# A 2-layer hybrid model on one core: the RWKV-7 recurrence with two chunks stacked on the partitions

## The chip, the core and the metric

The kernel runs as one launch on one core of a Trainium2 chip. TensorE (PE) multiplies and writes PSUM, which has 8 banks of 512 f32 for each of 128 partitions. VectorE (DVE) and ScalarE (ACT) read PSUM and SBUF, GpSimd (POOL) works on SBUF, SyncE (SP) issues DMAs. The engines run at their own pace and wait for each other through semaphores that the kernel sets by hand. The metric is the device time in microseconds (us); the kernel before has a median of 2312.39 us over 3 runs (2309.02 to 2317.84).

## The reference

A sequence of 512 tokens with 1024 channels passes a first block (stick-breaking attention beside a Mamba-2 scan), an RWKV-7 time mix, a gated feed-forward layer, a sparse attention and a second feed-forward layer, all in f32. The change concerns the RWKV-7 recurrence alone: 16 heads, each with a state of 64 values by 64 keys, over 512 steps.

```python
def _wkv7_step(state, inp):
    r_t, w_t, k_t, v_t, a_t, b_t = inp
    sa = jnp.einsum('bhvk,bhk->bhv', state, a_t)
    state = (state * w_t[:, :, None, :] + sa[..., None] * b_t[:, :, None, :]
             + v_t[..., None] * k_t[:, :, None, :])
    y = jnp.einsum('bhvk,bhk->bhv', state, r_t)
    return state, y
```

## The kernel before, in words

The stage (lines 1734 to 2029) computes the steps in 8 chunks of 64 tokens (LC, NCH). Activations lie with channels on the partitions: a tile of 128 partitions holds a pair of heads, 64 channels each, and there are 8 such pairs `p`. The stage before has put the decays into r, k, a and b, which lie in `rt`, `kt`, `at_`, `bt`. Within a chunk everything is a product of 64x64 blocks. With the Gram matrices of a and b (A·B), a and k (A·K), r and b, r and k, masked to earlier tokens, the chunk's output needs the inverse of I - A·B, which is triangular. It is built by doubling: first the blocks of two tokens, then in 5 levels (LEVELS) blocks of 4 to 64. `G_` holds the inverse so far, `GT_` its transpose; a level makes Q from A·B and `G_`, masks it, and adds G·Q to `G_` and the transposed product to `GT_`.

The eight chunks are taken in four pairs (`i`), and a chunk's carried part is done while the next pair's inverse is built. PE's order for a pair is `all_grams` (six calls of `gram`, then v, k and b of both chunks turned to tokens on partitions by products with an identity, `turn`), then for each level `q_level` and `g_level`, each for both chunks (`x`). After each of these halves of a level one step of the carried chunks 2i-2 and 2i-1 is placed: `make_w` (a·S + A·K·V), `make_u` (the inverse times W), `make_y` (the output: S, V and U, three products for each of 16 heads), `make_s` (the state's increment: two products for each head). All products of the stage are 64x64 blocks with 64 columns, with `half` the 64 rows and `side` the 64 columns of the array used; `corners` chooses which. VectorE takes every bank: `take_gram` masks, `take_q` masks, `take_g` adds twice, and in `carry` it copies W and U and updates the state. Pool adds the identity to the first blocks and masks their transposed form. ScalarE copies the turned tensors and Y. A product in f32 is two instruction pairs, each a weight load and a multiply.

No loop here is a loop on the chip: every product is an instruction of its own in PE's stream. SyncE's `stream` loads weights for other stages; its ring is full through this one.

Of the kernel before, what the change touches and what calls it, by code (L numbers as in the profile page):

```python
# [13 lines left out]
P = 128  # L14
T = 512
# [92 lines left out]
def program(nc, A, out, stop=None, dump=None):  # L108
# [23 lines left out]
    with ctx:  # L132
        F = [sb(f"act{i}", [P, KT, T]) for i in range(5)]
# [1369 lines left out]
        r, kx, v, xx, xm, a_, sig, tmp = F[1:9]  # L1503
# [125 lines left out]
        with nc.Block() as block:  # L1629
# [106 lines left out]
        with_b = [flat(sig)[:, i * 1024:(i + 1) * 1024] for i in range(4)]  # L1736
        with_k = [flat(tmp)[:, i * 1024:(i + 1) * 1024] for i in range(4)]
        GT_ = [aux[:, i * T:(i + 1) * T] for i in range(4)]
        G_ = [aux[:, 2048:2560], aux[:, 2560:3072]]
        Q_ = [aux[:, 3072:3584], late[:, 0:T]]  # L1740
        W_, U_, S_ = late[:, T:2 * T], stat[:, 0, :], stat[:, 1, :]
        names = ["grams", "gram_moved", "start_made", "q_made", "q_moved", "gn_made", "g_made", "g_moved", "gt_moved",
                 "turned", "turned_moved", "w_made", "w_moved", "u_made", "u_moved", "y_made", "y_moved", "s_made", "s_moved"]
        (grams, gram_moved, start_made, q_made, q_moved, gn_made, g_made, g_moved, gt_moved, turned, turned_moved, w_made, w_moved,
         u_made, u_moved, y_made, y_moved, s_made, s_moved) = (sem("wkv_" + n) for n in names)
        s_zero = sem("wkv_state_zeroed")
        with nc.Block() as block:
            @block.vector
            def _(dve):
                nc.vector.memset(S_, 0.0).then_inc(s_zero, 1)  # L1750
        HALVES = (slice(0, HD), slice(HD, P))
        by_pair = lambda t: t.rearrange("p (h l) -> p h l", h=8)
        over_pairs = lambda m: m.unsqueeze(1).to_broadcast([P, 8, m.shape[1]])
        pair_cols = lambda p, w=HD: slice(p * w, (p + 1) * w)
        SAME, CROSS = tuple(zip(HALVES, HALVES)), tuple(zip(HALVES, HALVES[::-1]))
        corners = lambda p: CROSS if p % 2 else SAME
        place = lambda p: pair_cols(p % 2 * 4 + p // 2)
        by_parity = lambda t: t.rearrange("p (b a l) -> p b a l", b=2, a=4)
        part_of = lambda bank: PS[:, bank:bank + 2, 0:T // 2].rearrange("p b (a l) -> p b a l", a=4)
        into = lambda p, side, bank: PS[side, bank + p % 2, p // 2 * HD:(p // 2 + 1) * HD]  # L1760
        Q_BANK, G_BANK, GT_BANK, W_BANK = (0, 2), (4, 2), (0, 4), 6
        over_parity = lambda m: m.unsqueeze(1).unsqueeze(1).to_broadcast([P, 2, 4, HD])
        ident64 = mat("ident64")[:, 0:HD]
        first_mask, first_mask_t = mat("first64")[:, 0:HD], mat("first64")[:, HD:P]
        pair_mask = lambda l: mat(f"pairs64_{(l - 1) // 2}")[:, (l - 1) % 2 * HD:((l - 1) % 2 + 1) * HD]

# [5 lines left out]

        with nc.Block() as block:
            @block.tensor
            def _(pe):
                def gram(c, bank, left, rights):
                    n = len(rights)
                    for p in range(8):
                        for j, right in enumerate(rights):
                            for half in HALVES:  # L1780
                                at0 = p * n + j if n == 2 else p % 2 * 4 + p // 2
                                dst = PS[half, bank + at0 // 8, at0 % 8 * LC:(at0 % 8 + 1) * LC]
                                mm = nc.tensor.matmul(dst, of_head(left, p, half, c), of_head(right, p, half, c), start=True, stop=True)
                    mm.then_inc(grams, 1)

                def turn(c, n, t):
                    i = 3 * c + n
                    if i >= 2:
                        pe.wait_ge(turned_moved, i - 1)
                    for p in range(8):  # L1790
                        for half in HALVES:
                            mm = nc.tensor.matmul(PS[half, 6 + i % 2, pair_cols(p)], of_head(t, p, half, c), ident64[half, :], start=True, stop=True)
                    mm.then_inc(turned, 1)

                def all_grams(i):
                    a, b = 2 * i, 2 * i + 1
                    if i:
                        pe.wait_ge(gt_moved, 10 * i)
                    gram(a, 4, at_, (bt,))
                    gram(a, 0, bt, (at_, rt))  # L1800
                    gram(b, 5, at_, (bt,))
                    gram(b, 2, bt, (at_, rt))
                    pe.wait_ge(gram_moved, 6 * i + 2)
                    gram(a, 0, kt, (at_, rt))
                    pe.wait_ge(gram_moved, 6 * i + 4)
                    gram(b, 2, kt, (at_, rt))
                    if i:
                        pe.wait_ge(y_moved, 2 * i - 2)
                        pe.wait_ge(s_moved, 4 * i - 4)
                    for c in (a, b):  # L1810
                        for n, t in enumerate((v, kt, bt)):
                            turn(c, n, t)

                def q_level(i, l):
                    for x in range(2):
                        if l == 1:
                            pe.wait_ge(start_made, 10 * i + 5 * x + 1)
                            pe.wait_ge(gram_moved, 6 * i + 5 + x)
                        else:
                            pe.wait_ge(g_moved, 8 * i + 2 * (l - 2) + x + 1)  # L1820
                            if x == 0:
                                pe.wait_ge(gt_moved, 10 * i + 2 * (l - 2) + 1)
                        c = 2 * i + x
                        nt = with_b[c % 4].rearrange("p (h w) -> p h w", h=8)
                        for p in range(8):
                            for half, side in corners(p):
                                mm = nc.tensor.matmul(into(p, side, Q_BANK[x]), nt[half, p, 0:LC], G_[x][half, place(p)], start=True, stop=True)
                        mm.then_inc(q_made, 1)

                def g_level(i, l):  # L1830
                    for x in range(2):
                        c = 2 * i + x
                        pe.wait_ge(q_moved, 10 * i + 2 * (l - 1) + x + 1)
                        if l == 1:
                            pe.wait_ge(gram_moved, 6 * i + 6)
                            pe.wait_ge(start_made, 10 * i + 5 * x + 5)
                        else:
                            pe.wait_ge(gt_moved, 10 * i + 2 * (l - 2) + x + 1)
                        if x == 0 and (i or l > 1):
                            pe.wait_ge(gt_moved, 10 * i + 2 * (l - 1))  # L1840
# [7 lines left out]
                        elif x == 1:  # L1848
                            pe.wait_ge(gt_moved, 10 * i + 2 * (l - 1))
# [838 lines left out]
```

## Time and profile before

| | before |
|---|---|
| median of 3 runs | 2312.39 us (2309.02 to 2317.84) |
| span of the profiled execution (first to last instruction) | 2300.0 us; its own device time beside it is not listed |
| PE busy | 2098.2 us (91%), 16054 multiplies |
| VectorE busy | 1301.8 us (57%) |
| ScalarE busy | 775.1 us (34%) |
| Pool busy | 268.3 us (12%) |
| mean granted TensorE clock | 0.965 of full |

The page's shares are means over the whole span, of which the stage of the change is a tenth. Its own windows, waits and timelines stand below. A busy PE is not a PE at its peak: a multiply's recorded time overlaps that of its neighbours, so what a group of them costs is read from where the next group starts.

### The profile page before, as it was taken

Reading aid. Unit: us, or ns where it says so; the run is one execution under the profiler, and the core shown is the slowest. Engines: PE = TensorE matmul, PEld = TensorE weight load, DVE = VectorE, ACT = ScalarE, POOL = GpSimd, SP = SyncE. Lnnn points to the kernel's source line nnn. Section 1 sums busy time; section 2 is a strip of 40 time slices with the busy share of each in tenths; the row PEclk is TensorE's granted clock in tenths of the full one; section 3 lists DMA queues with packets and bytes.
Section 4 is the critical chain, followed back from the end, with each engine's and each line's share of the span. In section 5 each row is a group of like instructions: output and inputs, shape, how many; then the busy total and the mean of one; then the engine's idle time right before and its main releaser. Section 6 shows DMA issues by size and latency. Waiting matters only on the chain. (4 is left out here: it accounts for less than half of the span.)

```text
span 2300.0 us, 37004 instructions
## 1 busy us (share of the span) xinstructions
PE 2098.2 (91%) x16054; PEld 1604.0 (70%) x16054; DVE 1301.8 (57%) x1837; ACT 775.1 (34%) x1119; POOL 268.3 (12%) x204
## 2 busy tenths in 40 slices
PE   7998989999979956888899999999958999999998
PEld 3885867887858716878466888886525666888885
DVE  2335756666454586555447676634395447676534
ACT  3434654444223350000224222322335634222322
POOL 0000003334400031111320000000005300000000
PEclk9997999999989988999989999999988999999999
DMA  7232002212313200000111333332310022333331
GB/s 281 92 101 75 1 10 80 67 56 73 101 55 113 79 18 3 4 4 4 37 55 64 92 101 94 99 92 80 99 62 1 1 74 64 93 100 95 98 93 45
DMA packets 47042, 158.63 MB, mean 69 GB/s; under 512 B 5328, under 2 KB 7504, under 8 KB 46880
## 3 DMA queue, kind: packets, MB, share of 16 engines
q1 hardware_dynamic: 45296, 151.84, 20.7%
q10 hardware_dynamic: 1584, 4.43, 0.6%
q8 instruction: 127, 2.08, 0.4%
q14 instruction: 35, 0.29, 0.0%
HBM read 154.10 MB, written 2.14 MB: 68 GB/s over the span
## 5 line engine op out<-in xcount | busy, mean ns | idle before, releaser
L947 PE MATMUL banks<-up_x_high,up_w_high 128*128 128x512 f32 x1056 | 412.2, 390 | 8.5 <-DVE up_w_low L941 3.9
L948 PE MATMUL banks<-up_x_low,up_w_high 128*128 128x512 f32 x1056 | 411.6, 390 | 0.0
L949 PE MATMUL banks<-up_x_high,up_w_low 128*128 128x512 f32 x1056 | 411.5, 390 | 0.0
L941 DVE TENSOR_TENSOR up_w_low<-weight_ring,up_w_high 128x1024 fp32r<-128x1024 f32 x132 | 161.6, 1226 | 269.4 <-ACT up_w_high L936 269.4
L936 ACT CAST up_w_high<-weight_ring 128x1024 fp32r<-128x1024 f32 x132 | 138.3, 1049 | 365.3 <-PE banks L949 340.7
L947 PEld LDWEIGHTS banks<-up_x_high,up_w_high 128*128 128x128 f32 x1056 | 198.5, 188 | 53.7 <-issue 11.6
L949 PEld LDWEIGHTS banks<-up_x_high,up_w_low 128*128 128x128 f32 x1056 | 198.6, 188 | 41.5
L948 PEld LDWEIGHTS banks<-up_x_low,up_w_high 128*128 128x128 f32 x1056 | 198.6, 188 | 40.9
L1483 POOL TENSOR_TENSOR hproj_w_low<-weight_ring,hproj_w_high 128x1024 fp32r<-128x1024 f32 x43 | 106.0, 2466 | 505.6 <-ACT hproj_w_high L1283 505.6
L1002 DVE SCALAR_TENSOR_TENSOR act<-banks,cols,act 128x511 f32<-128x511 f32 (+1 forms) x176 | 131.8, 749 | 6.3
L1158 PE MATMUL banks<-hproj_x_high,hproj_w_high 128*128 128x512 f32 x224 | 90.0, 402 | 5.1 <-DVE hproj_x_low L1434 3.4
L395 PE MATMUL banks<-rkv_x_high,rkv_w_high 128*128 128x512 f32 x192 | 75.7, 394 | 13.7 <-DVE rkv_x_low L457 13.5
L1159 PE MATMUL banks<-hproj_x_low,hproj_w_high 128*128 128x512 f32 x224 | 88.0, 393 | 0.0
L1160 PE MATMUL banks<-hproj_x_high,hproj_w_low 128*128 128x512 f32 x224 | 87.9, 392 | 0.0
L1044 ACT ACTIVATE act<-act 128x512 f32<-128x512 f32 x44 | 27.8, 632 | 159.2 <-DVE act L1002 159.2
L1283 ACT CAST hproj_w_high<-weight_ring 128x1024 fp32r<-128x1024 f32 x44 | 46.0, 1047 | 93.0 <-PE banks L1266 54.5
L419 DVE TENSOR_TENSOR qkv_w_low<-weight_ring,qkv_w_high 128x1024 fp32r<-128x1024 f32 x24 | 29.4, 1225 | 82.4 <-ACT qkv_w_high L415 82.4
L396 PE MATMUL banks<-rkv_x_low,rkv_w_high 128*128 128x512 f32 x192 | 75.4, 393 | 0.0
L397 PE MATMUL banks<-rkv_x_high,rkv_w_low 128*128 128x512 f32 x192 | 75.3, 392 | 0.0
L999 DVE TENSOR_SCALAR act<-banks,cols 128x512 f32<-128x512 f32 x88 | 70.8, 805 | 0.0
L419 DVE TENSOR_TENSOR rkv_w_low<-weight_ring,rkv_w_high 128x1024 fp32r<-128x1024 f32 x24 | 29.3, 1225 | 61.3 <-ACT rkv_w_high L415 61.3
L2485 PE MATMUL banks<-stat,act 128*128 128x128 f32 (+3 forms) x96 | 33.0, 492 | 33.8 <-PEq L2253 26.8
(474 smaller groups left out, 4241.0 us busy)
## 6 DMA issues: line engine op xcount, KB each, us to landing
weight_ring<-in_up SPq DMA_DIRECT2D x88, 512.0 KB, 3.6
weight_ring<-in_down SPq DMA_DIRECT2D x44, 512.0 KB, 3.6
weight_ring<-in_w_ada SPq DMA_DIRECT2D x24, 512.0 KB, 5.6
weight_ring<-in_w_rkv SPq DMA_DIRECT2D x24, 512.0 KB, 3.3
weight_ring<-in_w_in SPq DMA_DIRECT2D x20, 512.0 KB, 3.4
weight_ring<-in_w_out SPq DMA_DIRECT2D x16, 512.0 KB, 3.3
weight_ring<-in_w_q SPq DMA_DIRECT2D x8, 512.0 KB, 4.5
weight_ring<-in_w_k SPq DMA_DIRECT2D x8, 512.0 KB, 3.4
```

Of the source, the lines that this page charges most:

```text
L395: nc.tensor.matmul(PS[:, n, :], high, x_high[:, s % 2, :], start=k == 0, stop=False)
L396: nc.tensor.matmul(PS[:, n, :], high, x_low[:, s % 2, :], start=False, stop=False)
L936: nc.scalar.copy(w_high[:, n % 2, :], ring[:, i % RING, :]).then_inc(wh_made, 1)
L941: nc.vector.tensor_tensor(w_low[:, n % 2, :], ring[:, i % RING, :], w_high[:, n % 2, :].bitcast(f32), ALU.subtract).then_inc(wl_made, 1)
L947: nc.tensor.matmul(PS[:, bank, :], high, x_high[:, k, :], start=start, stop=False)
L948: nc.tensor.matmul(PS[:, bank, :], high, x_low[:, k, :], start=False, stop=False)
L949: return nc.tensor.matmul(PS[:, bank, :], low, x_high[:, k, :], start=False, stop=stop)
L1002: nc.vector.scalar_tensor_tensor(out=dst(n)[:, j:], in0=PS[:, n % 4, 0:T - j], scalar=w_col(n, taps - 1 - j), in1=dst(n)[:, j:], op0=ALU.m ...
L1158: nc.tensor.matmul(PS[:, bank, :], high, x_high[:, k, :], start=k == 0, stop=False)
L1159: nc.tensor.matmul(PS[:, bank, :], high, x_low[:, k, :], start=False, stop=False)
L1160: return nc.tensor.matmul(PS[:, bank, :], low, x_high[:, k, :], start=False, stop=k == 7)
L1483: nc.gpsimd.tensor_tensor(w_low[:, t % 2, :], ring[:, (first + 1 + t) % RING, :], w_high[:, t % 2, :].bitcast(f32), ALU.subtract).then_inc ...
```

## The change

Two chunks of a pair now share the partitions: for a head, one chunk's 64 tokens are on partitions 0 to 63 and the other's on 64 to 127. One call of `gram` multiplies k or b with a and r at once, 128 columns, which is why the five activation tensors become one (`both`) and two of them change places: a and r are then one operand with a step. The results stay in `table[c % 4]`, which has b's Gram blocks on one half of the partitions and k's on the other; V and U are later written over the A·K and A·B blocks there, so that Y and the state's increment each need one product of 128 rows where they had two of 64. Turns are transposes of 128x128, eight for each tensor; `GT_` is no longer computed beside `G_` by products but by transposing it on PE (`t_level`) and copying it on ScalarE (`take_t`), through one bank (`T_BANK`). The first blocks come from Pool alone (`start`: four masked quarters and an identity), in transposed form, and PE transposes them (`start_level`). Three of the eight carried steps move ahead of the levels, and one is placed after each level. A·K·V gets its own product, which ScalarE copies to W (`take_ak`) and VectorE adds a·S to. U is taken half by VectorE and half by ScalarE.

```diff
-F = [sb(f"act{i}", [P, KT, T]) for i in range(5)]
+both = sb("act", [P, 5, KT, T])
+F = [both[:, i] for i in range(5)]
...
-r, kx, v, xx, xm, a_, sig, tmp = F[1:9]
+r, kx, v, xm, xx, a_, sig, tmp = F[1:9]
...
+table = [(sig, tmp)[i // 2][:, i % 2 * 4:i % 2 * 4 + 4, :].rearrange("p a b -> p (a b)").rearrange("p (j t w) -> p j t w", j=2, t=8) for i in range(4)]
...
+T_BANK, AK_BANK, LAST_BANK = 4, 5, (4, 5)
...
+def at_and_rt(p, half, c):
+  return both[half, 1:5:3, p, c * LC:(c + 1) * LC][:, ::-1, :]
...
+    def gram(i, x, e):
+      c = 2 * i + e
+      if i or x:
+        pe.wait_ge(gram_moved, 4 * i + 2 * x + e - 1)
       for p in range(8):
+        for t, half in ((bt, HALVES[1 - e]), (kt, HALVES[e])):
+          dst = PS[half, 2 * e + p // 4, p % 4 * P:(p % 4 + 1) * P]
+          mm = nc.tensor.matmul(dst, of_head(t, p, HALVES[x], c), at_and_rt(p, HALVES[x], c), start=True, stop=True)
       mm.then_inc(grams, 1)
+    def turn(i, n, t):
+      if i or n:
+        pe.wait_ge(turned_moved, (0, 1, 3)[n] + 5 * i)
+      if n == 0 and i:
+        pe.wait_ge(last_moved, 2 * i)
+        pe.wait_ge(ak_moved, 2 * i - 1)
       for p in range(8):
+        mm = nc.tensor.transpose(PS[:, 4 + p // 4, p % 4 * P:(p % 4 + 1) * P], pair_of(t, i)[:, p, :], mat("ident"))
       mm.then_inc(turned, 1)
+    def start_level(i, x):
+      pe.wait_ge(start_made, 2 * i + x + 1)
+      if x == 0:
+        pe.wait_ge(turned_moved, 5 * i + 5)
+      else:
+        pe.wait_ge(t_moved, 10 * i + 1)
+      for m in range(4):
+        mm = nc.tensor.transpose(PS[:, T_BANK, m * P:(m + 1) * P], GT_[i % 2][x][:, m * P:(m + 1) * P], mat("ident"))
+      mm.then_inc(t_made, 1)
+    def q_level(i, l, x):
+      if l == 1:
+        pe.wait_ge(t_moved, 10 * i + x + 1)
+      else:
+        pe.wait_ge(g_moved, 8 * i + 2 * (l - 2) + x + 1)
+      for p in range(8):
+        for u in range(2):
+          nt = table[(2 * i + 1 - u) % 4]
+          mm = nc.tensor.matmul(PS[HALVES[p % 2], 2 * x + u, tile_cols(p // 2)], nt[HALVES[u], x, p, 0:LC], G_[x][HALVES[u], tile_cols(p)],
+                     start=True, stop=True)
+      mm.then_inc(q_made, 1)
+    def g_level(i, l, x):
+      pe.wait_ge(q_moved, 10 * i + 2 * (l - 1) + x + 1)
+      if l > 1:
+        pe.wait_ge(t_moved, 10 * i + 2 * (l - 1) + x + 1)
+      for p in range(8):
+        for u in range(2):
+          side, at0 = HALVES[p % 2], place(p // 2, u)
+          mm = nc.tensor.matmul(PS[HALVES[u], 2 * x + p % 2, T // 2 + p // 2 * HD:T // 2 + (p // 2 + 1) * HD], GT_[i % 2][x][side, at0], Q_[x][side, at0],
+                     start=True, stop=True)
+      mm.then_inc(g_made, 1)
+    def t_level(i, l, x):
+      pe.wait_ge(g_moved, 8 * i + 2 * (l - 1) + x + 1)
+      if x:
+        pe.wait_ge(t_moved, 10 * i + 2 * l + 1)
+      for m in range(4):
+        mm = nc.tensor.transpose(PS[:, T_BANK, m * P:(m + 1) * P], G_[x][:, m * P:(m + 1) * P], mat("ident"))
+      mm.then_inc(t_made, 1)
+    def last_level(i, x):
+      pe.wait_ge(q_moved, 10 * i + 9 + x)
+      pe.wait_ge(t_moved, 10 * i + 10)
+      if x:
+        pe.wait_ge(ak_moved, 2 * i)
+      for p in range(8):
+        for u in range(2):
+          side, at0 = HALVES[p % 2], place(p // 2, u)
+          mm = nc.tensor.matmul(PS[side, LAST_BANK[x], at0], Q_[x][side, at0], GT_[i % 2][x][side, at0], start=True, stop=True)
+      mm.then_inc(last_made, 1)
...
     def make_y(c):
+      pe.wait_ge(u_moved_act, c + 1)
+      pe.wait_ge(u_moved_dve, c + 1)
+      pe.wait_ge(v_put, c + 1)
       for p in range(8):
         for half in HALVES:
+          nc.tensor.matmul(PS[half, 7, tile_cols(p)], S_[half, tile_cols(p)], of_head(rt, p, half, c), start=True, stop=False)
+        for x, half in enumerate(HALVES):
+          mm = nc.tensor.matmul(PS[half, 7, tile_cols(p)], table[c % 4][:, x, p, 0:LC], table[c % 4][:, x, p, LC:P], start=False, stop=True)
       mm.then_inc(y_made, 1)
     def make_s(c):
       for p in range(8):
+        for x, half in enumerate(HALVES):
+          mm = nc.tensor.matmul(PS[half, 6, tile_cols(p)], keys(c)[:, p, x * HD:(x + 1) * HD], table[c % 4][:, x, p, 0:LC], start=True, stop=True)
       mm.then_inc(s_made, 1)
...
+    for i in range(NCH // 2):
+      if i:
+        make_ak(2 * i - 2)
+      gram(i, 0, 0)
+      gram(i, 0, 1)
+      carry(i, 0)
+      turn(i, 0, v)
+      gram(i, 1, 0)
+      gram(i, 1, 1)
+      carry(i, 1)
+      turn(i, 1, kt)
+      turn(i, 2, bt)
+      carry(i, 2)
+      start_level(i, 0)
+      start_level(i, 1)
       for l in range(1, LEVELS + 1):
+        for x in range(2):
+          q_level(i, l, x)
+        if l < LEVELS:
+          for x in range(2):
+            g_level(i, l, x)
+          if l == 1 and i:
+            make_ak(2 * i - 1)
+          carry(i, 2 + l)
+          for x in range(2):
+            t_level(i, l, x)
+        else:
+          carry(i, 7)
+          for x in range(2):
+            last_level(i, x)
+    make_ak(NCH - 2)
+    for step in range(8):
+      if step == 1:
+        make_ak(NCH - 1)
+      carry(NCH // 2, step)
...
+    def start(i, x):
+      if i:
+        pool.wait_ge(u_made, 2 * i - 2)
+      for q in range(2):
+        for u in range(2):
+          pool.wait_ge(gram_moved, 4 * i + 2 * x + 2 - u)
+          if q or u:
+            pool.wait_ge(start_part, 8 * i + 4 * x + 2 * q + u)
+          elif x:
+            pool.wait_ge(start_made, 2 * i + 1)
+          elif i:
+            pool.wait_ge(v_put, 2 * i - 1)
+          dst = by_row_half(GT_[i % 2][x])[HALVES[q], u]
+          src = table[(2 * i + 1 - u) % 4][HALVES[u], x].rearrange("p (m q) w -> p m q w", q=2)[:, :, q, 0:LC]
+          nc.gpsimd.tensor_tensor(dst, src, over(first_mask_t[HALVES[u], :], 4), ALU.mult).then_inc(start_part, 1)
+      pool.wait_ge(start_part, 8 * i + 4 * x + 4)
+      nc.gpsimd.tensor_tensor(by_pair(GT_[i % 2][x]), by_pair(GT_[i % 2][x]), over(ident64, 8), ALU.add).then_inc(start_made, 1)
+    def put_v(c):
+      half = HALVES[c % 2]
+      pool.wait_ge(ak_made, c + 1)
+      pool.wait_ge(turned_moved, 5 * (c // 2) + 1)
+      pool.wait_ge(start_made, min(c + 2 + c % 2 * 1, NCH))
       if c:
+        pool.wait_ge(v_put, c)
+      nc.gpsimd.tensor_copy(table[c % 4][half, :, :, 0:LC], pair_of(v, c // 2)[half].rearrange("p t (x w) -> p x t w", x=2)).then_inc(v_put, 1)
...
+    def take_t(i, l, x):
+      act.wait_ge(t_made, 10 * i + 2 * l + x + 1)
+      nc.scalar.copy(GT_[i % 2][x] if l else G_[x], PS[:, T_BANK, :]).then_inc(t_moved, 1)
+    def take_ak(c):
+      act.wait_ge(ak_made, c + 1)
+      if c:
+        act.wait_ge(u_made, c)
+      nc.scalar.copy(W_, PS[:, AK_BANK, :]).then_inc(ak_moved, 1)
```

## Rows read from the trace of the kernel before

**Rows 1.** Timeline of TensorE, the stage's two ends (start, us, engine, line, operation, tiles, count, idle before).

```profile
878.67 2.18 PE L1783 MATMUL banks<-w_out_act 64*64 64x64 f32 x36 [21.57 <-PEq L1747]
...
1111.55 7.11 PE L2054 MATMUL banks<-act,squares 128*128 128x512 f32 x16 [0.94 <-PEq L1773]
```

**Rows 2.** Windows of the stage: from:to, us, busy of each engine, clock, DMA.

```profile
878.00:895.00 17.00, 16.33 (x522) 16.36 (x526) 6.53 (x7) 2.92 (x5) 9.65 (x12) 0.90 0.02 4
921.00:937.00 16.00, 16.00 (x586) 16.00 (x590) 6.61 (x7) 3.51 (x6) 9.66 (x12) 1.00 0.01 4
937.00:979.00 42.00, 32.39 (x1344) 30.61 (x1339) 22.93 (x36) 1.17 (x2) 0.00 (x0) 1.00 0.02 4
1095.00:1111.50 16.50, 10.79 (x404) 9.97 (x394) 4.19 (x7) 1.17 (x2) 0.00 (x0) 1.00 0.01 3
```

**Rows 3.** Timeline of VectorE, a Q product and the ends of pairs.

```profile
906.85 0.69 DVE L1942 TENSOR_TENSOR aux<-banks,squares 128x512 f32<-128x512 f32 x1 [0.87 <-PE banks L1827]
...
920.14 0.69 DVE L1954 TENSOR_TENSOR aux<-banks,aux 128x512 f32<-128x512 f32 x1 [0.24 <-PE banks L1852]
...
936.58 0.69 DVE L1942 TENSOR_TENSOR aux<-banks,squares 128x512 f32<-128x512 f32 x1 [4.88 <-PE banks L1827]
...
978.35 0.69 DVE L1954 TENSOR_TENSOR aux<-banks,aux 128x512 f32<-128x512 f32 x1 [0.24 <-PE banks L1852]
```

**Rows 4.** DMA queues in 878 to 1111.5: kind: packets, MB, share.

```profile
q8 instruction: 60, 0.98, 1.8%
```

**Rows 5.** Waits of TensorE in the stage: releaser, us in total, times, longest.

```profile
PE banks L1852 <- issue: 8.5, 12, 1.3
...
PE banks L1895 <- issue: 0.4, 1, 0.4
```

**Rows 6.** Timeline of TensorE, in the levels of the first pair.

```profile
902.33 0.62 PE L1844 MATMUL banks<-aux 64*64 64x64 f32 x25 [0.66 <-issue]
...
906.13 1.14 PE L1827 MATMUL banks<-aux,rkv_act 64*64 64x64 f32 x58 [0.79 <-issue]
907.60 0.69 PE L1844 MATMUL banks<-aux 64*64 64x64 f32 x32 [0.32 <-DVE aux L1942]
908.11 1.04 PE L1852 MATMUL banks<-aux 64*64 64x64 f32 x30
```

**Rows 7.** Timeline of TensorE, products of an earlier stage in two column halves.

```profile
445.19 0.39 PE L1212 MATMUL banks<-ssd_wide,act 128*64 128x128 f32 x4
445.41 0.39 PE L1214 MATMUL banks<-ssd_wide,act 128*64 128x128 f32 x4
```

**Rows 8.** Timeline of TensorE, transposes and two products of a later stage.

```profile
1773.32 1.15 PE L2494 MATMUL banks<-squares,act 128*128 128x128 f32 x9
1774.39 0.64 PE L2512 MATMUL banks<-aux,ffn_act 128*64 128x512 f32 x1
...
1774.87 0.59 PE L2512 MATMUL banks<-aux,ffn_act 128*64 128x512 f32 x1
```

**Rows 9.** Groups of instructions in the stage, VectorE: busy us, mean ns, idle.

```profile
L1932 DVE TENSOR_TENSOR rkv_act<-banks,squares 128x1024 f32<-128x1024 f32 x16 | 19.6, 1224 | 14.2 <-PE banks L1783 14.2
```

**Rows 10.** Groups of instructions, ScalarE, of the whole span.

```profile
L2580 ACT COPY act<-banks 128x1280 f32<-128x1280 f32 x8 | 9.8, 1227 | 4.3 <-PE banks L2494 4.2
...
L2016 ACT COPY act<-banks 128x512 f32<-128x512 f32 x16 | 9.4, 585 | 112.9 <-PE banks L1792 112.9
```

**Rows 11.** Groups of instructions, Pool, of the whole span.

```profile
L1483 POOL TENSOR_TENSOR hproj_w_low<-weight_ring,hproj_w_high 128x1024 fp32r<-128x1024 f32 x43 | 106.0, 2466 | 505.6 <-ACT hproj_w_high L1283 505.6
...
L1996 POOL TENSOR_TENSOR aux<-aux,squares 128x512 f32<-128x512 f32 x8 | 10.1, 1267 | 150.4 <-DVE aux L1927 150.1
...
L2009 POOL TENSOR_TENSOR aux<-aux,squares 64x256 f32<-64x256 f32 x8 | 5.8, 721 | 0.6
```

**Rows 12.** Timeline of TensorE, the stage ahead: a product after an idle stretch.

```profile
832.86 3.80 PE L1571 MATMUL banks<-aux 16*128 16x512 f32 x16 [5.87 <-DVE aux L1696]
```

**Rows 13.** Windows, two microseconds of that product, the clock third from the end.

```profile
834.00:836.00 2.00, 2.00 (x16) 0.58 (x8) 1.03 (x2) 1.99 (x3) 0.00 (x0) 0.50 0.00 0
```

More of the change, by code:

```diff
@@ L1793, in turn @@
                     mm.then_inc(turned, 1)
[L1795 to L1828, printed above, removed]
@@ new lines, in make_ak @@
+                def make_ak(c):
+                    half = HALVES[c % 2]
+                    if c % 2:
+                        pe.wait_ge(ak_moved, c)
+                    else:
+                        pe.wait_ge(last_moved, c + 2)
+                    if c == 6:
+                        pe.wait_ge(turned_moved, 20)
+                    for p in range(8):
+                        for x in range(2):
+                            mm = nc.tensor.matmul(PS[HALVES[p % 2], AK_BANK, x * (T // 2) + p // 2 * HD:x * (T // 2) + (p // 2 + 1) * HD],
+                                                  table[c % 4][half, x, p, 0:LC], pair_of(v, c // 2)[half, p, x * HD:(x + 1) * HD], start=True, stop=True)
+                    mm.then_inc(ak_made, 1)
@@ L2007, in _ @@
-                    pool.wait_ge(start_made, 5 * c + 3)
-                    for half, side in CROSS:
-                        nc.gpsimd.tensor_tensor(of_parity(GT_[c % 4], 1)[side], of_parity(Q_[x], 1)[half], over_four(ident64)[half], ALU.add).then_inc(start_made, 1)
+                        put_v(2 * i - 2)
+                    start(i, 0)
+                    start(i, 1)
+                    if i:
+                        put_v(2 * i - 1)
+                put_v(NCH - 2)
+                put_v(NCH - 1)
@@ new lines, in _ @@
+                for i in range(NCH // 2):
+                    if i:
+                        take_ak(2 * i - 2)
+                    take_turned(i, 0)
+                    carry(i, 1)
+                    take_turned(i, 1)
+                    take_turned(i, 2)
+                    carry(i, 2)
+                    take_t(i, 0, 0)
+                    take_t(i, 0, 1)
+                    for l in range(1, LEVELS):
+                        if l == 1 and i:
+                            take_ak(2 * i - 1)
+                        carry(i, 2 + l)
+                        for x in range(2):
+                            take_t(i, l, x)
+                    carry(i, 7)
@@ L2029, in program @@
+                take_ak(NCH - 2)
+                for step in range(8):
+                    if step == 1:
+                        carry(NCH // 2, step)
+                        take_ak(NCH - 1)
+                    else:
+                        carry(NCH // 2, step)
+        give_up(9)
         checkpoint("wkv", ALL(r))
```

279 lines of the change are left out of this document (112 added, 167 removed).

## Prediction

> **What bounds the kernel now.** The change lies in one stage, so the stage was read before the page's totals. The timeline of TensorE gives its ends: the first Gram product starts at 878.67 and the next stage's first product at 1111.55 [rows 1], so the stage takes 232.9 us of the span. The windows [rows 2] show who is busy: PE almost wholly while the Gram products and turns run (16.33 of 17.0, then 16.00 of 16.0), 32.4 of 42 in the levels with the carried chunk; VectorE is next with 22.9 of 42. The timeline of VectorE [rows 3] gives the period: a pair of chunks ends at 920.83, the next at 979.04, so 58.2 us; from one pair's end to the next pair's first Q product taken (936.58) 15.75 us.
>
> Within the levels PE is not held by VectorE alone. Nine lines of PE idle on "issue", 23.1 us in 32 stalls; the first and the last of them stand in [rows 5]. The queue table says what comes in meanwhile: 60 instruction packets, 0.98 MB, so 16 KB each [rows 4], one per 3.9 us. A stall ends at 902.33, the next at 906.13, 3.80 us and some 128 load-and-multiply pairs later [rows 6]. Sixteen f32 products of 64 columns are 32 pairs: in four quadrants they start 16 ns apart (0.51 us for 32), in two 28 ns apart (0.93) [rows 6]; 128 pairs at 28 ns are 3.6 us. So both paces come to the rate at which instructions arrive, and the stage (7680 pairs, 60 packets) is bound by PE's instruction stream.
>
> **The change, part by part.** *Instructions.* Per pair of chunks there were 960 products: Gram 160, turns 96, Q 160, G 128, transposed G 160, carried chunks 256. Now 576 products and 64 transposes of one pair each: Gram 64, Q 160, G 128, last level 32, A·K·V 32, W 32, U 32, Y 64, S 32. That is 1216 pairs for 1920, 38 packets for 60, at 3.8 us 144 us: the stream no longer binds, and the 23.1 us of stalls go. What is late next is the chain from engine to engine, and I sum that.
>
> *Prices.* A Gram product now streams 128 columns, beside its neighbour in the other column half; in the nearest rows four such instructions take 0.22 us with both halves going [rows 7], so a call of 32 pairs costs 1.76 (3.5 if the halves took turns, which those rows exclude for full rows). A 128x128 transpose is 0.11 (nine in 1.15 with 0.27 for the last) [rows 8]. VectorE: 0.69 alone, 1.22 for 1024 columns [rows 3, 9]. ScalarE: 0.58 for 512; between that and 1.22 for 1280, 1.01 for 1024, two in a row 1.92 [rows 10]. Pool: 0.72 a quarter of the masking, 1.27 the identity, so with a hand-over each about 4.6 us per half; the copy of v is bounded by 1.27 and 2.47, and I take the upper [rows 11]. From VectorE's end (907.54) to PE's start (907.60) is 0.06 [rows 3, 6], used for all hand-overs; a product is seen 0.17 after its share of the pace.
>
> *A change of tile shape* is what the stage did not have and now has: full-array transposes between 64x64 products, and in Y, for each of eight head pairs, two 64x64 products with the state and two of 128 rows with the table, so 16 changes per Y. The nearest rows go from 128*128 to 128*64: the last transpose is through at 1774.31, the next load starts at 1774.39, and its product's successor follows after 0.48, where 512 columns take 0.43 [rows 8]. So 0.08 idle plus 0.05 for a weight load that nothing hides, 0.13 to 0.14; before a 128-column load I take 0.20. Ends: 0 (this pair of shapes may mix freely) and 0.33 (a product's whole flight, 0.22 [rows 6], and a 0.11 load). I take 0.14, the row. Y then costs 16 x (0.107 + 0.14) = 4.0 us, where streaming alone is 1.87 and the old Y was 96 pairs at 29 ns, 2.8. The Trainium skill (TensorEngine Tiling, Key Properties) says that changing the tiling mode, as against the tile, drains TensorE. No run here shows 64x64 beside 128x64, but by that rule the change of shape inside Y is a drain too, and without it the first rival below holds.
>
> *Front of a pair* (0 is the last add of the pair before). PE: A·K·V 0.93, two Grams 3.52, W 0.51, change 0.20 and turn of v 0.87, change 0.14 and two Grams 3.52, U 0.93, change 0.20 and turn of k 0.87; seen at 12.0. ScalarE copies two halves, 1.92: 14.0. All three turns share banks 4 and 5, so the turn of b waits, and is seen at 15.1; its two copies end at 17.1. PE meanwhile makes Y from 15.1 to 19.2, longer than that cover. Then the first start transpose (seen at 20.0), its copy (20.6), the second, which waits for the one transpose bank (21.2). First Q product at 21.3, against about 15.6 before. Pool ends its second half near 16 (last Gram taken 11.4, plus 4.6), so the masking is hidden by Y; if Y were 1.87 it would still be (16.9). Its copy of v stands ahead of the masking in its queue, waits for A·K·V (1.2) and is through at 3.7, before the first Gram that the masking needs is taken (6.0).
>
> *A level.* Q 0.69, VectorE 0.69, G 0.69, VectorE 0.69, transpose 0.72, copy 0.58, second transpose 0.55, six hand-overs of 0.06, leaving the transposes 0.09: 5.1 us; the other half fits between. The next Q needs only the first add, but stands behind both transposes in PE's order, and the second waits for ScalarE to empty bank 4. With the carried steps, which come on PE before the transposes: level 1 (A·K·V and S) 6.7, level 2 (W) 5.3, level 3 (U) 5.6 as ScalarE copies U first, level 4 (Y and its copy) 8.7, level 5 (S, last product and add) 5.0: 31.3.
>
> So a pair is 21.3 + 31.3 = 52.6 (58.2 before). The first pair has no carried chunk and the cold start that it has now: 18.0 + 4 x 5.06 + 4.2 = 42.4 (920.83 - 878.67 = 42.2). The two chunks left over: W 2.5 with its add, U 2.1, Y 4.2, S and state 2.5, W 1.5, U 1.9, Y 4.2, copy and barrier 0.9: 19.8 (16.5 before). Stage: 42.4 + 3 x 52.6 + 19.8 = 220.0 against 232.9, 12.9 less. One tensor for five, the exchanged places of two of them and the spare cost no instruction; the weight ring moves nothing in this stage [rows 4], so nothing follows. The profiled span is 2300.0, 12.4 below the median of 2312.39 (runs 2309 to 2318), which I take as what lies around it: span 2287, time **2299**.
>
> **Rivals.** *Shapes mix freely*: every change costs nothing. Y is 1.87 and ends inside ScalarE's cover, the front shrinks to 18.6, the levels to 6.45, 4.95, 5.5, 6.45 and 4.85, a pair to 46.8, the first pair to 40.6, the end to 15: 196; with some 3 us of stalls left, where a packet's 128 pairs would run in under 3.8 us, 199, so **2278**. For it: quadrants of different rows and columns go at once [rows 6, 7]. Against: [rows 8].
>
> *The clock falls.* Before a product of an earlier stage PE sat idle 5.87 us, and the clock there is 0.50 of full, 1.2 of 2.4 GHz [rows 12, 13]; in the present end of the stage it is busy 10.8 of 16.5 and keeps 1.00 [rows 2]. Now, from the end of U to Y, some 4 us hold two turns and two waits only. At half speed Y's streaming gains 1.9, transposes and the first level 2.5: 4.4 x 3, and 2 in the first pair, +15: **2314**, no difference to measure. The Trainium skill (TensorE: Matmul & The Clock Gate, Part 4) says that transposes do not count as activity for the clock as products do. By it those 4 us are idle, and the time is this rival's; no run here has transposes alone for so long.
>
> *Changes of shape cost a whole flight*: 0.33 each. The path holds about 128 of them in eight Ys and 50 elsewhere, less what ScalarE covers: 155 that count (220 = 199 + 155 x 0.135). From 0.22 each the stage is slower than now; at 0.33 it is 250, +17: **2329**. Its place is Y, at both ends of the pair. For it: 128 back-to-back changes leave nothing to overlap the flight. Against: 0.08 idle in [rows 8].
>
> **Chances.** Forecast 0.50, free shapes 0.25, clock 0.13, dear changes 0.12. The forecast's own range is 2291 to 2307 (a change at 0.09 to 0.18). The range to hold 8 in 10 reaches from the free shapes, 2275, to 2318. A measurement here can tell some 0.5%, 11.6 us, from no change: faster is below 2300.8, which is all of the free shapes and a little over half of the forecast, 0.53; slower the dear changes, 0.12; the rest 0.35.
>
> **What would show it.** Instruction packets near 38 and PE's idle on issue near 0. Y's products spread over 4.0 us, with steps of about 0.25 us each for its sixteen segments (right), over 1.9 (free), or over 6 (dear). A level without carried work of 5.1 us, whose second transpose waits for ScalarE. The first Q product 21 us after the last add, with PE, not Pool, released last. A granted clock below 1.00 inside the stage is the second rival. I am wrong at the root if Gram calls take 3.5 us, or if PE still stalls on issue every 3.8 us.

## The result, and the profile after

The changed kernel takes 2319.81 us (median of 14 runs, 2317.00 to 2326.74), the one before 2309.36 in as many runs beside it (2303.52 to 2317.84): ratio 1.0053, 95% interval 1.0042 to 1.0064. It is slower, by 10 us between the medians and by 12 by the ratio. Forecast were 2299 and a range up to 2318: the sign is wrong, and the time lies 2 us above the range.

The profiled execution has a span of 2318.8 us (2300.0 before). Its stage ends are read from the timeline of TensorE, as in [rows 1], and the ends of the pairs (the last add) from that of VectorE, as in [rows 3]; columns as there.

```profile
879.16 0.44 PE L1791 MATMUL banks<-act,w_out_act 64*64 64x128 f32 x1 [21.57 <-PEq L1751]
...
1126.43 10.13 PE L2154 MATMUL banks<-act,squares 128*128 128x512 f32 x16 [0.94 <-PEq L1781]
```

```profile
907.46 0.69 DVE L1969 TENSOR_TENSOR aux<-banks,squares 128x512 f32<-128x512 f32 x1 [11.01 <-PE banks L1822]
...
931.02 0.69 DVE L1983 TENSOR_TENSOR aux<-banks,aux 128x512 f32<-128x512 f32 x1 [0.24 <-PE banks L1853]
...
953.65 0.69 DVE L1969 TENSOR_TENSOR aux<-banks,squares 128x512 f32<-128x512 f32 x1 [10.05 <-PE banks L1822]
...
988.28 1.34 DVE L1983 TENSOR_TENSOR aux<-banks,aux 128x512 f32<-128x512 f32 x2
...
1041.66 1.34 DVE L1983 TENSOR_TENSOR aux<-banks,aux 128x512 f32<-128x512 f32 x2
...
1099.54 1.34 DVE L1983 TENSOR_TENSOR aux<-banks,aux 128x512 f32<-128x512 f32 x2
```

The stage takes 1126.43 - 879.16 = 247.3 us, where 220.0 were forecast and 232.9 were taken before. Cut at the last adds (931.71, 989.62, 1043.00, 1100.88):

| part | forecast | after | over | e9, at full clock but for two short falls |
|---|---|---|---|---|
| first pair | 42.4 | 52.6 | 10.1 | 46.3, with 4.1 of added products |
| pair 1 | 52.6 | 57.9 | 5.3 | 54.4 |
| pair 2 | 52.6 | 53.4 | 0.8 | 53.5 |
| pair 3 | 52.6 | 57.9 | 5.3 | 54.0 |
| end | 19.8 | 25.6 | 5.8 | 21.7 |
| stage | 220.0 | 247.3 | 27.3 | 229.9 |

Pair 2 shows that the schedule is nearly the one forecast; pairs 1 and 3 hold the same work and are 4.5 us longer. The windows of the changed kernel say what differs (columns as in [rows 2]; the clock is third from the end).

```profile
881.00:893.00 12.00, 12.00 (x104) 11.34 (x102) 3.64 (x3) 1.01 (x1) 4.15 (x5) 0.50 0.00 0
913.00:928.00 15.00, 11.01 (x424) 8.94 (x419) 7.74 (x12) 3.52 (x7) 0.00 (x0) 1.00 0.01 3
932.00:942.00 10.00, 10.00 (x224) 9.77 (x221) 4.63 (x5) 1.60 (x2) 4.68 (x6) 1.00 0.01 3
932.00:954.00 22.00, 19.05 (x376) 16.76 (x376) 6.54 (x7) 7.96 (x10) 9.37 (x11) 1.00 0.01 2
978.00:985.00 7.00, 6.23 (x86) 4.71 (x88) 0.06 (x1) 1.76 (x3) 0.00 (x0) 0.50 0.01 2
1012.00:1056.00 44.00, 37.51 (x1088) 32.90 (x1080) 22.92 (x32) 9.73 (x16) 7.70 (x9) 1.00 0.01 3
1058.00:1070.00 12.00, 11.23 (x143) 8.18 (x145) 0.72 (x2) 3.77 (x5) 0.95 (x1) 0.50 0.01 2
1110.00:1132.00 22.00, 17.84 (x175) 12.16 (x176) 8.30 (x9) 1.75 (x3) 5.55 (x1) 0.50 0.17 43
```

The clock is 0.50 of full (1.2 of 2.4 GHz) in four stretches: the first pair's front, level 4 of pair 1, the front of pair 3, and the end with what follows it. PE need not be idle for that: it is busy 12.00 of 12.0 us in the first row. In level 4 and in the end the fall comes within a Y, 0.8 and 2.8 us after its start (975.5 and 1108.6), with PE busy. Before, it was 1.00 in the whole stage but for its first 3 us (0.90 as the mean of the first 17 [rows 2]). Over all 14 runs the mean clock is 0.942 to 0.952, and 0.960 to 0.964 in the runs of the kernel before that stand beside the experiments.

What the change was to remove is gone: the instruction packets and the stalls on issue, against [rows 4, 5].

```profile
q8 instruction: 38, 0.62, 1.0%
```

```profile
PE banks L1842 <- ACT aux L2083: 12.3, 16, 0.8
...
PE banks L1833 <- issue: 1.7, 3, 1.0
```

38 packets were forecast for 60, 38 came; "issue" fell from 23.1 us to 1.7. The longest waits are now the second transposes for ScalarE (L1842, 16 of 0.77), as forecast. A Y at full clock, and one of its steps at half (timeline of TensorE):

```profile
947.74 0.33 PE L1896 MATMUL banks<-act,stat 64*64 64x64 f32 x4
948.00 0.34 PE L1898 MATMUL banks<-rkv_act 128*64 128x64 f32 x4
...
950.64 0.34 PE L1898 MATMUL banks<-rkv_act 128*64 128x64 f32 x4
950.90 0.66 PE L1811 MATMUL banks<-squares,aux 128*128 128x128 f32 x4
...
978.38 0.48 PE L1896 MATMUL banks<-act,stat 64*64 64x64 f32 x4
978.79 0.48 PE L1898 MATMUL banks<-rkv_act 128*64 128x64 f32 x4
```

Eleven steps from 947.74 to 950.64 are 0.264 each, so a Y of sixteen is 4.2 us (946.69 to 950.90; forecast 0.247 and 4.0); at half clock a step is 0.41 and a Y 6.6.

Of the 18.8 us that the span grew, 0.5 lie ahead of the stage, 14.4 in it, and 1.3 behind: the sixteen products of L2154 start at 0.50 and take 10.13 where L2054 took 7.11, and the group after them (L2160) starts 11.8 us after the first instead of 10.5. The other 2.6 are in no stage of the change and within what runs of one kernel differ by.

### The profile page after: what moved, and what is told of

Same layout as the page of the kernel before. It is cut to its first block and busy times, and to the rows that moved or that the text cites. A ratio compares the mean times of both kernels' runs of the same rounds, so it can differ in the third digit from the quotient of the medians.

```text
span 2318.8 us, 31425 instructions
## 1 busy us (share of the span) xinstructions
PE 2117.4 (91%) x13270; PEld 1597.2 (69%) x13270; DVE 1277.7 (55%) x1797; ACT 814.2 (35%) x1171; POOL 268.8 (12%) x204
## 5 line engine op out<-in xcount | busy, mean ns | idle before, releaser
L1969 DVE TENSOR_TENSOR aux<-banks,squares 128x512 f32<-128x512 f32 x20 | 13.8, 692 | 90.0 <-PE banks L1822 90.0
```

## The experiments

The theory after the result (A): the schedule is as forecast and the granted clock is the miss. Its rivals: the new shapes and the longer chain are slow at any clock; the clock falls, but for another reason than the one named. Ratios are to the kernel before on the same chip in the same job, where its median was 2302.03 (e1 to e4), 2305.77 (e5 to e8), 2305.65 (e9 to e11) and 2305.90 (e12); it was 2309.36 where the expected times come from, so a ratio is the fairer measure, and 2309 times it is compared with the expectation. "Stage" is from the state's memset to VectorE's first instruction of the next stage: 233.7 before, 248.1 after. The edits are shown shortened.

**e1, warm start.**

```diff
   (stage ahead, after its last products)
+  pe.wait_ge(bonus_made, 1)
+  for _ in range(6):
+    nc.tensor.matmul(PS[:, 0, :], mat("ones"), squares[:, 0:T], start=True, stop=True)
```

> The changed kernel with six full-array products (128x128 by 512 columns, into bank 0, results unused) put into the 21.6 us in which TensorE idles ahead of the stage. Theory A (the clock is the whole of the miss): the first pair's front is 28.5 us from the state's memset to the first Q taken, because all its Gram products run at clock 0.50; started at 1.00 they keep it, as in the fronts of pairs 1 and 2, and the front is 18 to 19 us: some 10 us less, 2310. Rival B (Gram calls on one row half and full-array turns are slow by themselves, whatever came before): the front stays at 28 us and the time at 2320. Rival C (Gram calls on one row half let the clock fall again): it starts at 1.00 and drops within the Gram calls; 3 to 5 us less, 2316.

Ratio 1.0075 (1.0051 to 1.0099), stage 246.8: no gain in the time. The stage is 1.3 us shorter and starts 2.6 later, behind the added products. Windows of e1:

```profile
880.00:882.00 2.00, 0.76 (x6) 0.22 (x6) 0.48 (x1) 0.00 (x0) 0.00 (x0) 1.00 0.00 0
882.00:884.00 2.00, 2.00 (x40) 2.00 (x38) 0.19 (x1) 0.00 (x0) 0.00 (x0) 1.00 0.03 8
884.00:886.00 2.00, 2.00 (x26) 2.00 (x24) 1.03 (x1) 0.00 (x0) 0.00 (x0) 0.58 0.00 0
886.00:888.00 2.00, 2.00 (x13) 1.67 (x10) 1.22 (x1) 0.00 (x0) 0.10 (x1) 0.50 0.00 0
```

The Gram calls begin at 881.81, 1.24 us after the last added product, with clock 1.00. It falls at 884.3, 2.5 us later (0.58 is the mean of 884 to 886), while PE is busy with Gram products and nothing else, and it stays down although PE shows 2.00 of 2.00. So rival C describes what happened, though not its time (3 to 5 us less): here these calls do not hold the clock. In other company they do: in the fronts of pairs 1 to 3 of the changed kernel the same calls, behind A·K·V and with W, a turn and U among them, ran at 1.00 throughout (932 to 942 above for pair 1).

**e4, both row halves.** In the change, all products of a Gram call stand on one half of the array's rows (`of_head(t, p, HALVES[x], c)`, one `x` for a call); before, the two halves alternated.

```diff
-def gram(i, x, e): ... one row half x
+def gram(i, n):
+  for p in range(8):
+    for s in range(2):
+      for x, e in ((0, n), (1, 1 - n)):   # both row halves in turn
+        t, half = ((bt, HALVES[1 - e]), (kt, HALVES[e]))[s]
+        ... the same product into the same bank
```

> The changed kernel with its Gram calls joined two by two, so that products of both row halves alternate (all four quadrants busy, as in the Gram products of the kernel before); the same products into the same banks. Theory A with the Gram calls as the reason in the first front: the clock rises within 4 us of the stage's start, as before the change (there at 881.5), the first front goes from 28.5 to some 17 us, the other fronts lose 1 to 3 us as Gram products take about 2 us a call pair instead of 3.5: 2300 to 2305. Rival: the Gram calls are not the reason, the clock stays at 0.50 until the first Q products whatever their order; only the Gram time shrinks, 4 to 7 us in the first front: 2310 to 2315.

Ratio 1.0004 (0.9991 to 1.0017), stage 233.7, first front (memset to first Q taken) 29.1 to 21.6 us. Windows of e4:

```profile
878.00:880.00 2.00, 1.88 (x36) 1.91 (x40) 0.00 (x0) 0.00 (x0) 0.00 (x0) 0.50 0.03 8
880.00:882.00 2.00, 2.00 (x42) 1.83 (x35) 0.59 (x1) 0.00 (x0) 0.00 (x0) 0.81 0.00 0
882.00:884.00 2.00, 0.57 (x11) 0.33 (x13) 1.77 (x2) 1.01 (x1) 0.00 (x0) 1.00 0.00 0
...
936.00:938.00 2.00, 2.00 (x24) 1.45 (x20) 0.00 (x0) 1.80 (x2) 1.69 (x3) 0.50 0.00 0
```

The order does two things. First, the clock rises sooner: 2.7 us after the first Gram product in e4, as in the kernel before (2.8), and 4.1 and 5.9 us, behind the first call, in e6 and e7, which have the same order. Started at 1.00, as in e1, it stays there through the alternating calls; window of e11:

```profile
878.00:886.00 8.00, 5.99 (x144) 5.22 (x144) 3.58 (x4) 1.01 (x1) 0.00 (x0) 1.00 0.01 4
```

With one row half to a call the rise takes 11 us in e10 and e12, whose turn of v is longer, and in the changed kernel, e3, e5 and e8 it comes behind the first Q products. Second, alternating products are faster at the same clock. The first calls up to the first turn, at 0.50 in both, in e6 and then in the changed kernel:

```profile
879.82 0.48 PE L1794 MATMUL banks<-act,w_out_act 64*64 64x128 f32 x2 [21.57 <-PEq L1751]
...
883.44 1.30 PE L1805 MATMUL banks<-squares,act 128*128 128x128 f32 x8
```

```profile
879.16 0.44 PE L1791 MATMUL banks<-act,w_out_act 64*64 64x128 f32 x1 [21.57 <-PEq L1751]
...
886.19 1.97 PE L1801 MATMUL banks<-squares,act 128*128 128x128 f32 x8
```

They take 3.6 us for 7.0. Two such pairs of calls stand in a front, so at an unchanged clock the order alone would save 6.8 of the 7.5 us. So the order of the Gram products is what keeps the first front long and slow, but e4 does not say how much of its gain is the clock: its time stands for 2310, which is the rival's. Nor do these runs tell the row halves from the number of products in the same time. The gain is 11 us by the ratio and not 15 to 20: Gram calls done sooner leave more waiting behind them, the first front falls again from 891 on, where PE waits for Pool, and the fronts of pairs 1 and 2, which kept 1.00 in the changed kernel, fell too (935 to 949 and 990 to 1004).

**e3 and e5, one change of shape in a Y.**

```diff
 for p in range(8):
   for half in HALVES:
-    nc.tensor.matmul(..., S_ ..., rt ..., start=True, stop=False)
+    nc.tensor.matmul(..., S_ ..., rt ..., start=p == 0, stop=False)   # e3: start=True
+for p in range(8):
   for x, half in enumerate(HALVES):
     mm = nc.tensor.matmul(..., table ..., table ..., start=False, stop=True)
```

> The changed kernel with Y in another order: first all sixteen 64x64 products with the state, then all sixteen of 128 rows with the table, so one change of shape inside a Y instead of fifteen. Price of a change as forecast (0.14): Y goes from 4.2 to about 2.0 us at full clock, and saves 2 us in each of level 4 and the end's two, and 1 to 2 in a front, where ScalarE's copies then end last: 12 to 15 us, 2305 to 2308, if the clock keeps its level. If changes are free and Y is slow for another reason: 4.2 as now, 2320. If the shorter Y leaves TensorE emptier and the clock lower for longer, half of the gain or more is lost: 2312 to 2320.

> e3's order of Y again, with the start flag on the first product with the state of each half alone: e3 set it on every one, which lost the sums of the products before it in that bank, so e3's output was not the reference's and this one's is. Theory A (a change costs 0.14, and a Y with fifteen of them leaves the clock lower than one of two plain runs): as e3, Y 2.1 us at full clock, stage 223 us against 248, 2294 to 2298. If the flag had any share in e3's time: 2300 or more.

e3 leaves the flag on every product with the state, which drops the sums opened before in the same bank, so its output lacks them; e5 mends that. e3: 0.9973 (0.9961 to 0.9984), stage 223.2. e5: 0.9951 (0.9935 to 0.9967), stage 225.8. A Y of e5 at full clock (start of the first, of the second kind, of what follows):

```profile
1089.82 1.15 PE L1896 MATMUL banks<-act,stat 64*64 64x64 f32 x32 [0.83 <-ACT rkv_act L2100]
1090.90 1.15 PE L1899 MATMUL banks<-rkv_act 128*64 128x64 f32 x32
1091.88 1.10 PE L1905 MATMUL banks<-rkv_act,act 128*64 128x64 f32 x32
```

2.06 us for 4.22, with 14 changes fewer: 0.154 a change, the forecast's 0.14 within a tenth. Eight Ys of 2.2 are 17 us; the stage lost 22 to 25. The stretches at 0.50 behind the first front are shorter too (3 to 7 us in two fronts and the end, none in a level 4), which can be the rest; it was not measured apart.

**e2 and e9, holding the clock with products of unused results.** Both start with products ahead of the stage, as e1. e2 has them of 512 columns, e9 (shown) of 256 and also between the first pair's Gram calls.

```diff
+def busy(bank, n):
+  for _ in range(n):
+    nc.tensor.matmul(PS[:, bank, 0:T // 2], mat("ones"), squares[:, 0:T // 2], start=True, stop=True)
...
 gram(i, 0, 0)
+if i == 0: busy(4, 2)    # and behind each of the other three
...
 turn(i, 1, kt)
+pe.wait_ge(gram_moved, 4 * i + 3)
+busy(0, 4)
 turn(i, 2, bt)
...
 t_level(i, l, 0)
+busy(0, 1)
 t_level(i, l, 1)
```

> The changed kernel with the six products ahead of the stage and further ones into bank 0 where TensorE waits: five between the turns of k and b (2.1 us of waiting there), one between the two transposes of each level and of each start (0.77 of waiting), one to four in the waits of the two chunks left over at the end. Theory A: clock 1.00 in the whole stage; first front 28.5 to 19, level 4 of pair 1 13.3 to 8.8, front of pair 3 26.1 to 22, end 25.6 to 20, and some 4 us after the stage; products that outlast their wait cost 1 to 3 us: 2293 to 2299. Rival B (changes of shape and the longer chain are the miss): the products only add, 2320 to 2325.

> The changed kernel, its Y with fifteen changes and its Gram calls on one row half as they are, held at full clock with products whose results are unused: five of 256 columns in the idle time ahead of the stage, two between and behind the first pair's Gram calls (eight, 3.4 us of its path), four between the turns of k and b, one between the two transposes of a level, one to three in the waits of the end. Theory A (at full clock the stage takes what was forecast, 220): 220 plus the 3.4 and some 1 to 3 where products outlast their wait, so 224 to 228, nothing at 0.50 after the Gram calls, and a time of 2293 to 2299. Rival (the schedule itself is longer than forecast): 232 or more at clock 1.00, 2303 or more.

e2: ratio 1.0068 (1.0044 to 1.0092), stage 239.3: the clock held but for 7 us, and the products cost what it gave; five take 4.3 us in a wait of 2.1. That is its profiled run, the fastest of five (2310, with a median of 2317); its time stands for 2325, the rival's. e9: 0.9990 (0.9976 to 1.0004), stage 230.8, from first product to first product 229.9. Windows of e9:

```profile
884.00:900.00 16.00, 14.45 (x144) 11.91 (x144) 4.90 (x4) 4.11 (x5) 8.31 (x10) 1.00 0.01 1
901.00:904.00 3.00, 2.93 (x30) 2.01 (x34) 0.00 (x0) 1.00 (x2) 0.00 (x0) 0.60 0.00 0
906.00:1092.00 186.00, 166.97 (x4359) 140.51 (x4350) 82.01 (x115) 48.31 (x72) 31.62 (x37) 1.00 0.01 3
1093.00:1096.00 3.00, 3.00 (x47) 2.75 (x45) 0.52 (x1) 0.52 (x1) 1.04 (x1) 0.50 0.00 0
```

17 of the 27 us come back with nothing changed but the added products. Of the 229.9, 4.1 are products put into the path (twice 1.06 and twice 0.97) and some 3 the two short falls: 222 to 223 at full clock, 2 or 3 more than forecast, in the pairs. So the clock is most of the miss in the stage, but not all of it, and e9's time missed its expectation: the ratio stands for 2307, where 2293 to 2299 was expected and the rival said 2303 or more. The stage's 17.3, less 2.8 for a later start (the products ahead of it end at 880.75), would make 2305 of 2319.8. The rival's stage, 232 or more at 1.00, did not come.

**e8, e10 and e12, what the transposes do.** e8 makes each an f32 product with the identity (two pairs for one), e10 only the turns, e12 issues each transpose twice.

```diff
-mm = nc.tensor.transpose(dst, src, mat("ident"))
+mm = nc.tensor.matmul(dst, src, mat("ident"), start=True, stop=True)   # e8, e10
+for _ in range(2): mm = nc.tensor.transpose(dst, src, mat("ident"))    # e12
```

> The changed kernel with every transpose made as an ordinary f32 product with the identity: the same values, two pairs in place of one, so 0.22 us in place of 0.11. Price at full clock: 0.9 us in each level and start (two on its path), 1.7 in the turns of a front: 6 a pair, 24 in all. If it is the transposes that leave the clock to fall: level 4 of pair 1, the front of pair 3 and the first Q of pair 0 keep 1.00, which gives 15 to 20 back: 2320 to 2328. If transposes or products make no difference to the clock: the stretches at 0.50 stay where they are, 2340 to 2346.

> e8 with the turns of v, k and b alone made as products; the transposes of starts and levels stay. Price 0.87 for each turn: 1.7 to 2.6 a pair, 7 to 10 in all. If the turns alone let the clock fall: no stretch at 0.50 from the first Q on but for the end, which has no turns and keeps its own: 2317 to 2322. If transposes of the levels are as much the cause: level 4 and a front still fall in one pair or another, 2324 to 2330.

> The changed kernel with every transpose issued twice into the same place: TensorE streams as many columns for them as for e8's products with the identity, but as transposes. Theory A' (e8 kept 1.00 because its turns are products): the stretches at 0.50 are there as in the changed kernel or longer, in the fronts, level 4 and the end; e8's price of 24 and no gain, so 2345 to 2362. Rival (e8 kept 1.00 because TensorE was busy for longer, whatever with): clock 1.00 from the first Q on, and e8's time, 2335 to 2339.

| | ratio | mean clock of its four runs | at 0.50 behind the first front |
|---|---|---|---|
| e8 | 1.0131 (1.0115 to 1.0147) | 0.958 to 0.961 | nowhere in the stage |
| e10 | 1.0080 (1.0065 to 1.0095) | 0.952 to 0.957 | front of pair 3, end |
| e12 | 1.0119 (1.0101 to 1.0137) | 0.951, 0.952, 0.959, 0.959 | front of pair 3, end |

The same stretch of the end, e8 and then e12:

```profile
1134.00:1146.00 12.00, 8.21 (x178) 6.47 (x176) 2.75 (x4) 1.69 (x3) 0.00 (x0) 1.00 0.01 1
```

```profile
1134.00:1146.00 12.00, 8.96 (x122) 6.98 (x124) 2.69 (x4) 0.58 (x1) 0.00 (x0) 0.50 0.00 0
```

In the profiled executions e8 holds 1.00 and e12 does not, which speaks for the kind of instruction. But two of e12's four runs have e8's mean clock, its time is not above e8's, and the end, which has no transposes, differs between the two as well. One execution is also little to go by: e8 and e10 are the same program up to the first starts, and in the second pair of Gram calls one is at 0.50 and the other at 1.00. Windows of e8 and then e10:

```profile
892.00:894.00 2.00, 2.00 (x22) 2.00 (x20) 0.49 (x1) 0.00 (x0) 0.17 (x1) 0.50 0.00 0
```

```profile
892.00:894.00 2.00, 2.00 (x40) 1.88 (x36) 1.23 (x1) 0.00 (x0) 0.72 (x1) 1.00 0.04 8
```

That transposes as such let the clock fall is therefore not shown. The Trainium skill (TensorE: Matmul & The Clock Gate, Part 4) says that a transpose does not count as busy in the way that a product does. These runs neither refute nor prove it. By the ratios e8 stands for 2340, the time of its rival (transposes make no difference), e12 for 2337, also its rival's (2335 to 2339, busy for longer with whatever), although its profiled run has the falls of A', and e10 for 2328, the branch in which the levels matter as well.

**e6, e7 and e11, the parts together.** e6 is e4 with e5; e7 adds products of 256 columns in the waits (17 of them in the first pair, where PE waits for Pool); e11 adds to e7 a warm start and the turn of b as a product.

> e4 and e5 together. Theory A: the first front falls from 29.1 (e5) to 21.6 us as in e4, level 4 and Y stay as in e5: 7 to 10 us below e5, 2286 to 2290. Against it: in e4 the clock fell in the fronts of pairs 1 and 2 and at the end, since shorter Gram calls leave more waiting in a front; a Y of 2 us may not bring it back, and then the gain of e4 is given back in the fronts: 2292 to 2298.

> e6 with products of 256 columns (0.43 us each at full clock, results unused) in TensorE's waits: four between the turns of k and b, one between the two transposes of a level (0.77 of waiting), seventeen in the first pair, where TensorE waits for Pool, one to three in the waits at the end. Theory A: no stretch at 0.50 from 882 on; the first front drops by 3 us more (its last transposes, Q and G at full clock), the other fronts and the end by 2 to 4 each where e6 has a stretch at 0.50, less up to 2 us where products outlast a wait: 2278 to 2286. If the clock is not what holds e6's fronts: 2288 to 2295.

> e7 with two more edits: five products of 256 columns ahead of the stage (its first 7 us ran at 0.50 in e7), and the turn of b made as a product (0.87 more in each front, just ahead of Y, where e7 still has 4 to 5 us at 0.50 in three fronts). Theory A: first front 21.2 to 18 or 19 us; the three fronts win 2 each and pay 0.9: 2276 to 2280 against e7's 2282. If the falls in e7's fronts have another cause than transposes: front 1 us longer each, 2281 to 2284.

e6: 0.9913 (0.9899 to 0.9926), stage 217.6. e7: 0.9898 (0.9884 to 0.9912), stage 214.4. e11: 0.9905 (0.9890 to 0.9919), stage 211.3. All three are faster than both kernels: than the one before, e6 by 0.9% with two reorderings alone, e7 by 1.0%. e11's shorter stage does not show in its time: it was to come 2 to 6 us below e7 by A and came out level with it, as its rival had it. e6 and e7 come out at 2289 and 2286 by the ratio, the upper ends of what was expected; e6 still has falls of 3 to 10 us in every front and in the end.

## Why the prediction was wrong, point by point

The step that failed is the sum's clock. The prediction took 1.00 for the whole stage but "the cold start that it has now", and gave "the clock falls" a chance of 0.13 and 15 us. The runs showed 0.50 from the stage's start to 910.6, in level 4 of pair 1, in the front of pair 3 and in the end, 25 us in all. That is the rival's clock, but mostly not in the rival's place. Two pieces of the reasoning were wrong.

- **The first pair, priced at 2 more by the rival, cost 10.1 more.** The cold start of before ends after 3 us, under Gram products of both row halves. The change puts one row half into each call: e1 shows the clock falling under such products from 1.00, e4, e6 and e7 that with the same products in alternation it is up after 2.7 to 5.9 us, and e9 that the first pair takes 42.2 us with the clock held, the added products taken off. The prediction took over the 3 us with the products changed, and never asked what a Gram call does to the clock. Why these calls held 1.00 in the later fronts and not here stays open.
- **Busy time was read as what holds the clock.** "Busy 10.8 of 16.5 and keeps 1.00" [rows 2] was the case against the rival; after the change PE is busy 12.00 of 12.0 at 0.50, and the clock falls within a busy Y. The rival saw the stretch from U to Y in the fronts (it fell there once in three, 5.3 us), and neither level 4 (5.3 once) nor the end (5.8).

Right, with their measured values:

- **The instruction stream**: 38 packets forecast, 38 found; stalls on issue 1.7 us.
- **A change of shape**: 0.14 forecast, 0.154 by e5; a Y 4.0 and 4.2. Both rivals on it (0 and 0.33) are refuted. The row it was read from has another pair of shapes, so that it came this near is in part luck. The Trainium skill (TensorEngine Tiling (Array Packing), Key Properties) says that changing the tiling mode drains TensorE. A price above 0 agrees with that. The forecast took the sixteen-step Y as given: in another order of the same products it is 2.06.
- **Gram calls**: 1.76 forecast for 32 pairs; VectorE starts on two calls' results 1.73 apart in pair 3 (1046.06 and 1047.79). **A level** without carried work: 5.06 forecast, 5.0 each (913.12 to 928.11 in three).
- **The front**: 22.05 from the last add to the first Q taken, by 21.3 and the Q, 21.94 in pair 1 (931.71 to 953.65), with PE, not Pool, last: the first start transpose follows Y's last step without a wait (950.64, 950.90). Pair 2 is 53.4 for 52.6; e9's pairs are 53.5 to 54.4, so the levels with carried work were sized 1 us too short.

One more term was mis-sized without deciding: what lies around the span. 12.4 us was taken, from the profile's 2300.0 and the median; the profiled run of the changed kernel took 2320.6 for a span of 2318.8, so 1.8. Most of the 12.4 was one execution faster than the median.

So of the gain that was forecast, 12.9 us, the schedule earns about 10 at full clock, by e9's stage, and the clock takes 25 us in the stage and 1.3 behind it.

What stays open besides: which of the transposes, the waits and the interleaved Y let the clock fall in the fronts, in level 4 and in the end. The same work kept 1.00 in pair 2 and lost it in pairs 1 and 3, and from kernel to kernel the falls are in other pairs, so one profiled execution does not tell them apart; e8 against e12 was meant to, and did not.

## What to carry to other kernels

When a change makes TensorE's work fewer and shorter, price each stretch at both levels of the clock, and do not carry a stretch's clock over when its products change, however busy the engine shows. Order 64-row products so that both row halves alternate, which took half the time here, and group products of one shape, since a change between 64x64 and 128x64 costs 0.15 us; the two reorderings turned 0.5% slower into 0.9% faster. Products of unused results in the waits win little more (e6 to e7, 0.15%, less than their intervals can tell apart), and nothing where they outlast the wait.

## What the runs showed of the hardware

- In the first front, Gram products on one row half, PE busy 2.00 of 2.00, saw the granted clock fall from 1.00 to 0.50 2.5 us after they began (e1) and, with a turn among them, stay at 0.50 for 12 us of full busy time (after); alternating between the row halves they saw it rise after 2.7 us (e4) and keep 1.00 (e11). In the fronts of pairs 1 to 3 those on one row half ran at 1.00 (after).
- At a clock of 0.50, 32 Gram products (64x64 blocks, 128 columns) take 7.0 us on one row half (after) and 3.6 alternating (e6).
- A change between 64x64 and 128x64 products costs 0.154 us in a row of such changes at 1.00 (e5 against after); at half clock a step of two such pairs takes 0.41 for 0.264.
- The clock of the same program differs from run to run (e8 and e10 in the first front), and the time with it: e12's two runs at a mean of 0.959 took 2331 us, those at 0.951 and 0.952 took 2341 and 2338.
